# Who makes eight low parts of the gate weights: VectorE or GpSimd

### What is the reference?

```python
hn = rms_norm(h, norm1_g[l])
q, k, v, u, g_na, g_ssm = jnp.split(hn @ w_in[l], IN_SPLITS, axis=-1)
y_na = neighbourhood_attention(q, k, v, na_rpb[l]) @ w_proj_na[l]
y_ssm = s5_branch(u, ...) @ w_proj_ssm[l]      # two scans over the tokens
mixed = jax.nn.sigmoid(g_na) * y_na + jax.nn.sigmoid(g_ssm) * y_ssm
h = h + mixed @ w_out[l]
h = h + conv_gated_ffn(rms_norm(h, norm2_g[l]), ...)
```

### What was edited?

GpSimd makes the low parts of the eight units, seven of them before it waits for the last table, and the eighth behind its first attention bias. VectorE makes none there and no longer waits for the low parts of the units before.

```diff
@@ gpsimd
+            for t in range(KH - 1):
+                lo_unit(pool, U_G + DEPTH + 4 * G_SCAN, t)
             pool.wait_ge(s_gm, KH)
             pool.memset(bm[:, :, 0:N_META], 0.0).then_inc(s_bz, 1)
             bias_reach(0)
-            pool.wait_ge(s_lo, U_G + DEPTH + 4 * G_SCAN + KH)
+            lo_unit(pool, U_G + DEPTH + 4 * G_SCAN, KH - 1)
@@ vector
             g_make(1)
-            dve.wait_ge(s_lo, U_G + DEPTH + 4 * G_SCAN)
             for t in range(KH):
-                lo_unit(dve, U_G + DEPTH + 4 * G_SCAN, t)
                 if t % 4 == 2:
                     dve.wait_ge(s_used, U_G + 4 * G_SCAN + t + 2)
                     gate_block(gate_na, 2 * (G_SCAN + t // 4), three_and_one if t == 2 else ps[:, 0:2, 0:NL])
                 if t + 1 < KH:
                     strip_out(t + 1)
                 if t + 2 < KH:
                     g_make(t + 2)
```

### What does the profiler show before the change?

The page is one execution under the profiler, slowest core; times in us unless marked ns, Lnnn a source line. Parts: engine busy times, 40 slices in busy tenths (PEclk is TensorE's granted clock), DMA queues, the critical chain, the costliest instruction groups (busy, mean ns, idle before and its releaser), DMA issues.

```text
span 1442.9 us, 30202 instructions
## 1 busy us (share of the span) xinstructions
PE 1423.9 (99%) x11710; PEld 1360.9 (94%) x11710; DVE 602.4 (42%) x1129; ACT 662.2 (46%) x893; POOL 1003.5 (70%) x471
## 2 busy tenths in 40 slices
PE   9999999999899999999999999999999999999997
PEld 9999999988899999999999999999999998888886
DVE  7967888886664255443222222222222221003002
ACT  6445544423354654445444444444444443334334
POOL 3000078821788788888888888888888887888885
PEclk9999999999999999999999999999999999999999
DMA  9896466655766455755555555555555656555553
GB/s 298 250 218 207 137 200 195 187 138 157 206 184 194 147 183 181 252 190 187 177 187 179 187 177 188 177 186 180 183 182 182 185 179 203 187 189 178 195 186 130
DMA packets 238912, 271.48 MB, mean 188 GB/s; under 512 B 22000, under 2 KB 224112, under 8 KB 238576
## 3 DMA queue, kind: packets, MB, share of 16 engines
q1 hardware_dynamic: 228576, 257.09, 57.8%
q10 hardware_dynamic: 10256, 13.26, 2.7%
HBM read 262.06 MB, written 8.26 MB: 187 GB/s over the span
## 4 chain that ended last, share of the span: by engine, by line
PE 86%; DVE 7%; issue 2%; DVEq 2%; POOL 1%; ACT 1%; DMA 0%; ACTq 0%; POOLq 0%
PE ps L1490 22%; PE ps L1492 21%; PE ps L1491 21%; PE ps L1816 6%; PE ps L1814 6%; PE ps L1815 6%; DVE ps L1015 3%; DVE scan_states L1203 3%; DVEq L1202 2%; PE ps L1591 1%; POOL w_lo L521 1%; DVE scores L1279 1%; PE ps L1648 1%; PE ps L1578 0%; PE ps L1697 0%
## 5 line engine op out<-in xcount | busy, mean ns | idle before, releaser
L521 POOL TENSOR_TENSOR w_lo<-w_raw,w_hi 128x1024 fp32r<-128x1024 f32 x405 | 973.8, 2412 | 374.3 <-ACT w_hi L517 374.2
L517 ACT ACTIVATE w_hi<-w_raw 128x1024 fp32r<-128x1024 f32 x464 | 490.3, 1060 | 658.9 <-PE ps L1492 498.3
L1490 PE MATMUL ps<-act_hi,w_hi 128*128 128x258 f32 (+2 forms) x2432 | 695.1, 286 | 1.2 <-DVE act_lo L954 1.2
L1492 PE MATMUL ps<-act_hi,w_lo 128*128 128x258 f32 (+2 forms) x2432 | 690.2, 284 | 0.0
L1491 PE MATMUL ps<-act_lo,w_hi 128*128 128x258 f32 (+2 forms) x2432 | 688.7, 283 | 0.0
L1490 PEld LDWEIGHTS ps<-act_hi,w_hi 128*128 128x128 f32 x2432 | 460.8, 189 | 6.7 <-issue 4.6
L1491 PEld LDWEIGHTS ps<-act_lo,w_hi 128*128 128x128 f32 x2432 | 461.7, 190 | 0.1
L1492 PEld LDWEIGHTS ps<-act_hi,w_lo 128*128 128x128 f32 x2432 | 459.8, 189 | 0.0
L1814 PE MATMUL ps<-w_hi,hidden_hi 128*128 128x512 f32 x352 | 139.4, 396 | 0.0
L1816 PE MATMUL ps<-w_lo,hidden_hi 128*128 128x512 f32 x352 | 139.2, 396 | 0.0
L1815 PE MATMUL ps<-w_hi,hidden_lo 128*128 128x512 f32 x352 | 139.2, 395 | 0.0
(11 more groups left out here) (234 smaller groups left out, 1464.5 us busy)
## 6 DMA issues: line engine op xcount, KB each, us to landing
w_raw<-in_w_up SPq DMA_DIRECT2D x176, 512.0 KB, 3.5
w_raw<-in_w_in SPq DMA_DIRECT2D x128, 512.0 KB, 4.1
w_raw<-in_w_down SPq DMA_DIRECT2D x88, 512.0 KB, 3.6
w_raw<-in_w_out SPq DMA_DIRECT2D x32, 512.0 KB, 3.4
w_raw<-in_w_proj_na SPq DMA_DIRECT2D x16, 512.0 KB, 3.4
w_raw<-in_w_proj_ssm SPq DMA_DIRECT2D x16, 512.0 KB, 3.4
w_raw<-in_w_glu SPq DMA_DIRECT2D x8, 512.0 KB, 3.5
xT<-in_tokens ACTq DMA_DIRECT2D x1, 2176.0 KB, 8.7
```

The costliest lines, as they stand in the source:

```text
L517: act.activation(slot(whi, k), slot(raw, k), ACT.Copy).then_inc(s_hi, 1)
L521: pool.tensor_tensor(slot(wlo, k), slot(raw, k), slot(whi, k).bitcast(F), ALU.subtract).then_inc(s_lo, 1)
L1490: mm(o, slot(whi, k)[:, cols], xh[:, kt, lo:lo + n], start=kt == 0, stop=False)
L1492: ins = mm(o, slot(wlo, k)[:, cols], xh[:, kt, lo:lo + n], start=False, stop=kt == units * UKT - 1)
```

### How long did it take before?

| | before |
|---|---|
| time, median of 3 | 1439.2 us (1439.0 to 1440.35) |
| profiled execution, its time / its span | 1444.96 us / 1442.9 us |
| TensorE matmul busy | 1423.9 us, 99% |
| VectorE busy | 602.4 us, 42% |
| ScalarE busy | 662.2 us, 46% |
| GpSimd busy | 1003.5 us, 70% |
| low parts by GpSimd (line 521) | 405, mean 2412 ns |
| low parts by VectorE (line 521) | 59, mean 1234 ns |

### What happened to the run time?

The kernel now needs 0.73% more time.

| | before | after |
|---|---|---|
| time, median | 1439.2 us (1439.0 to 1440.35) | 1449.89 us (1449.56 to 1450.95) |
| profiled execution, its time / its span | 1444.96 / 1442.9 us | 1449.78 / 1448.1 us |
| GpSimd busy | 1003.5 us | 1022.8 us |
| VectorE busy | 602.4 us | 598.9 us |

The ratio is 1.0073, with a 95% interval of 1.0061 to 1.0085: the change costs 10.7 us. VectorE is busy for only 3.5 us less, though it lost eight subtractions of 1.234 us (9.9 us).

A forecast was written before the change was run, and what follows sets the result against it. TensorE, busy for 99% of the span, was taken to bound the kernel. Five rounds at 1.5 us plus 2.2 and 2.3 us made 12 us more, for a forecast of 1451 us, range 1445 to 1456.

The forecast's parts named there:

- its seven terms: State output: five rounds at 1.5 us each, 2.2 us at the first unit, 2.3 us behind the gate block; sum 12 us.
- VectorE and GpSimd exclude each other for whole instructions: State output: VectorE's table tensor_tensors, both inputs in SBUF, wait for about one GpSimd subtraction; one took 2.20 us more.
- the amount of work nor a shared bandwidth: Rival in the follow-ups: shared bandwidth or GpSimd's work per round counts; expected 1450 us or more with pieces; no chance given.
- Taking the subtraction from VectorE brings next to nothing: State output rounds: VectorE loses a 1.23 us subtraction, but TensorE's own work still takes about 5.9 us.
- The first table loses 2.2 us, the round behind the gate block 2.3 us: State output: GpSimd is ready as VectorE is about to make first strip and table, and as the gate-block round's table starts.
- Five rounds lose 1.5 us each because GpSimd gets in ahead of the last add: State output: GpSimd holds from K + 3.85 to K + 6.2, add ends at K + 7.4; round 7.4 instead of 5.9 us.
- The way to the other side, a jam that might break up: VectorE's scaling of scores (12.16 us for four, TensorE waits 3.8 us) breaks up: 1435.4 us without round losses; faster 3%.
- Late low parts or late ring slots: Follow-up rival: GpSimd hands over low parts and ring slots later than VectorE did; later start expected over 1450 us; no chance given.

### Why was the prediction right, and where a step of it was not?

The prediction was 1451 us (1445 to 1456), slower with 89%; measured were 1449.89 us. It was made from a sum of 12 us, and 10.7 us came. That the sum came so near is in part luck: two of its seven terms stand for a collision that did not happen, and a loss by another cause took their place.

**VectorE and GpSimd exclude each other for whole instructions: right, and the main cause.** The change moves eight subtractions of the gate weights' low parts to GpSimd, where they start just as VectorE makes the tables that TensorE needs next. In three rounds the table's last add, both inputs in SBUF, took 3.27 to 3.29 us instead of 1.23, and TensorE stood waiting: 4.1 us in all. With the first table (1.8 us) and the table behind the gate block (2.2 us) the collisions make 8.2 us of the 11.3 us by which TensorE was later at the last strip; the other 3.2 us are a slow TensorE behind the two larger ones (below). Two experiments show that the collision is the cause and not the work. With one wait more, which starts each GpSimd subtraction only after the table is made, the same eight subtractions on the same engine cost 1.5 us in place of 10.7 (1440.68 us). With each subtraction cut in four pieces the add took 1.64 us and those three rounds were back at 5.87 to 5.89 us (1446.01 us in all), though the bytes were the same. Neither the amount of work nor a shared bandwidth explains that. The Trainium skill says in "SBUF — State Buffer", section "SBUF: two separate sides", that the port pair that the two engines share is an exclusive lock held for the whole instruction, also for a VectorE operation with two SBUF inputs against a GpSimd one that reads SBUF. The trace agrees: 2.05 us more for one add beside a GpSimd subtraction of 2.59 us.

**Taking the subtraction from VectorE brings next to nothing: right.** TensorE's round was 5.87 us before the change and never became shorter in any kernel with VectorE relieved; the best rounds of the kernel with the subtractions in pieces were 5.87 us.

**The first table loses 2.2 us, the round behind the gate block 2.3 us: right.** They lost 1.8 and 2.2 us. The instructions held up were the strip operation ahead of the first table (2.13 us instead of 0.25) and the first multiplication behind the gate block (2.92 us instead of 0.68).

**Five rounds lose 1.5 us each because GpSimd gets in ahead of the last add: wrong for two of them.** Three rounds lost 1.37, 1.35 and 1.39 us by the collision. In the first of them the add started 3.9 us behind the round's start, as forecast, and the round lasted 7.24 us where 7.4 was forecast. The other two, each right behind one of the two larger losses, lost 1.71 and 1.44 us to TensorE's clock. TensorE had waited for VectorE, 2.3 and then 0.6 us at the first, 3.6 us at the second, and in the stretches from 307 to 311 and from 331 to 335 us, where these two rounds begin, the granted clock was 0.54 and 0.57, that is 1.2 instead of 2.4 GHz for most of them. ScalarE may write a high part only when TensorE has used an older unit. Because TensorE was slow, ScalarE began it 4.1 us into the first of these rounds (2.4 us into the next), GpSimd's low part started at 312.00 us, and the add had been under way since 311.16 us and took its usual 1.23 us. With only the first and the fourth subtraction left on GpSimd, and none at work in these two rounds, they still lasted 7.67 and 7.41 us, and the kernel took 1447.10 us: two subtractions alone cost 7.9 us, of which some 3.3 us (7.67 - 5.87 and 7.41 - 5.90) are the slow clock. The step that failed is that in these two rounds the add was to be held up, and that a wait of TensorE was priced at its own length; here each of the long ones was paid again in the next round. Before the change TensorE waited 0.5 and then 1.3 us at the first place and 1.4 us at the second, and the clock stayed at 1.00.

**The way to the other side, a jam that might break up: empty.** The first profile of before showed VectorE's scaling of scores held up for 11.5 us and TensorE idle for 3.8 us. A second profile of the unchanged kernel had no such wait and took 1439.12 us, beside a median of 1439.17, where the first had taken 1444.96. So the 3.8 us could not be taken off the median. This jam too cost more than its wait: the granted clock was 0.79 from 368 to 384 us, and the execution took 5.8 us more than the median.

**Late low parts or late ring slots: no part.** Among TensorE's waits in the state output there is none for a low part, and making them still later within their round (the run with the extra wait) made the kernel 9.2 us faster.

### What carries over to other kernels?

Before moving work from VectorE to GpSimd, look at what VectorE does at the moment at which the moved instruction becomes ready. If that has both inputs in SBUF and lies on the path to TensorE, a long GpSimd instruction is paid, less the slack that VectorE had (here 1.4 us of the 2.05 us by which the add grew), however idle both engines look on average; put it behind the critical instruction with a wait, or cut it short, and count the added lengths of both engines against the round. And price a TensorE wait of 2 to 4 us with the slow stretch behind it: in the three kernels that had such waits in the state output it added 1.4 to 1.8 us each time, and behind waits of 1.3 to 1.7 us there was none.

### What did the runs show of the hardware?

A VectorE tensor_tensor in the state output waited for at most one GpSimd instruction, and the two took turns: with GpSimd's subtractions cut into pieces of 256 columns three multiplications in a row took 1.24, 1.21 and 1.21 us instead of 0.68.

Where the inputs lie decides. In the kernel before, GpSimd subtracts without a gap from 514.76 to 522.05 us, and VectorE meets it with two kinds of tensor_tensor of the same size:

```profile
516.67 0.43 DVE L1343 TENSOR_TENSOR mix_ring<-ps,gate_na 128x258 f32<-128x258 f32 x1 [2.47 <-PE ps L1492]
...
517.35 0.41 DVE L1343 TENSOR_TENSOR mix_ring<-ps,gate_na 128x258 f32<-128x258 f32 x1
...
518.17 4.17 DVE L1349 TENSOR_TENSOR mix_ring<-mix_ring,glu_ring 128x258 f32<-128x258 f32 x2
```

With one input in PSUM (`ps`) it takes 0.41 to 0.43 us; with both in SBUF two of them take 4.17 us, where two at 512.52 us, with GpSimd idle, took 0.77 us.

A tensor_scalar did not always get its turn. In the first profile of the kernel before, one of those that scale the attention scores took 11.49 us while GpSimd ran its subtractions and bias additions without a gap, from 366 to 377.9 us, and it ended with GpSimd's first pause. In a second profile of the same kernel, with the same row of GpSimd instructions, the longest was 2.56 us. Why one execution had it and the other not was not found out.
